# Second attention loop: scores in three PSUM banks, ten block turns in three banks, a round's scores issued last by TensorE

## The chip, the cores and the metric

The kernel runs on one core of one Trainium2 chip. The metric is the device time of one execution in microseconds (us); the time of a kernel is the median of its runs.

## The reference, cut to what matters

One encoder layer over 1024 positions of width 1024, in float32: a SwiGLU block, a hybrid mixer, a second SwiGLU block, a final norm. The change lies in the mixer's attention: 8 heads of 64 channels, queries in chunks of 64, each chunk seeing its own chunk and the 8 before it, with a clipped relative bias.

```python
# one chunk i of 64 queries; kb, vb are the keys and values of its own and the 8 previous chunks
s = einsum('bqhd,bkhd->bhqk', qc, kb) * sm_scale + bias
s = where(key_pos >= 0, s, NEG_INF)
p = softmax(s, axis=-1)
y = einsum('bhqk,bkhd->bqhd', p, vb)
...
y_conv = gate_b * causal_depthwise_conv(gate_c * xc, w_conv, b_conv)
y = concatenate([rms_norm(y_attn), rms_norm(y_conv)]) @ w_out
```

## The kernel before, in words

The positions are split into two halves of 512 (`mx` 0 and 1); `mixer(mx)` runs once for each, and each has an attention loop. All engines have in-order instruction lists written out by hand; semaphores tie them together. The change concerns the loop of `mx` 1, "loop 2".

Loop 2 has 4 query tiles of 128 (`qt`), each with 8 heads: 32 units `s`, taken in 16 rounds `r` of two units, `s = 2r` and `s + 1`. Each tile sees 5 key tiles, so a unit's scores are 128x640. What happens to a unit:

- TensorE, `score_pair` (L3229): the scores of two heads side by side, each head in its own half (64 rows) of the array. A head's 640 columns don't fit a PSUM bank (512), so a head takes a pair of banks, products of 512 and 128 columns; the two heads take `pair[0]` and `pair[1]`, four banks.
- VectorE, `scores` (L2619): adds the bias, writes the negated sum to `s_sb` (four buffers) and takes the row minimum `nmax`; two instructions, the second reads the accumulator.
- ScalarE, `softmax` (L1645): the exponential in place with its row sum.
- TensorE, `prob_mm` (L3253): turns the unit's 5 blocks, each in two halves, into two banks, `tpair`. Both units of a round use the same two banks, one after the other.
- ScalarE copies the turned blocks of even units to `pT` (`act_copy`, L1655), VectorE those of odd units (`probs`, L2636).
- TensorE, `value_pair` (L3274): the value products of a round's two heads into bank 7, a round later.

Four units of scores are ahead of the turns (`AHEAD`). TensorE's order in round r is: turn of unit s, value products of round r-1, turn of unit s+1, scores of units s+4 and s+5. The scores wait for `s_done` of all units before them, since there is one set of score banks.

Around it, per query tile: `y_recip` (L2649) takes 1/sum, `r_expand` (L1662) spreads it over 64 columns, `rrec_turn` (L3287) turns that into bank 6, `r_copy` (L1669) copies it to `ysq`, and `y_mul` (L2658) multiplies bank 7 by it into `ya`; `y_square` (L1676) squares it for the norm. Bank 7 is single: the first value products of the next tile (rounds 5, 9, 13) wait for `y_mul` of the tile before. In loop 2 before, VectorE has `y_mul` in rounds 4, 8, 12 ahead of that round's `scores`, and ScalarE has `r_copy` ahead of that step's `softmax`.

Into the same loop the convolution's norm is woven: four squares on ScalarE (L1629), added up by GpSimd (L1053), `norm_stats` (L2841) and `norm_spread` (L2863) on TensorE, `mean` (L1829) on VectorE, a power on GpSimd (L934), and the spread result copied to `rstd` by ScalarE (L1213) at step 7. `rrec_turn` of the first tile waits for that copy, because bank 6 holds the spread. Then `conv_first` (L2602, VectorE, steps 9, 13, 17, 21), `conv_part` (L1634, ScalarE), `conv_lo` (L1059, GpSimd), and the output weights' high parts (L1200, ScalarE) and low parts (`out_lo`, L1029, GpSimd). In the last two rounds TensorE starts the output projection (`early_out`).

The order of ScalarE's list in loop 2 is what the loop in this excerpt says (`early` is 2 there):

```python
for s in range(UNITS):
    qt = s // HEADS
    if by_act(mx, s):
        act_copy(s)
    ...
    if mx == 1 and s % HEADS == 0 and qt:
        r_copy(qt - 1)
    if s + early < UNITS:
        softmax(s + early)
    ...
    if mx == 1 and s == CONV_SPREAD[mx]:
        spread(NORM_CONV[mx], col(rstd, mx * T, T))
```

Of the kernel before, what the change touches and what calls it, by code (L numbers as in the profile page):

```python
# [120 lines left out]
def build(nc, xT, w_ada, c_row, small, w_f1i, w_f1o, w_mix, w_mo, w_f2i, w_f2o, bias_ext, out):  # L121
# [97 lines left out]
    rexp = [at("rexp", DA, F32, R_H + 28 * KB), sq]  # L219
# [4 lines left out]
    pT = at("pT", 3 * BANDW, F32, R_HID + 48 * KB)  # L224
    pT3 = at("pT3", BANDW, F32, R_HID + 80 * KB)
# [19 lines left out]
    with ctx:  # L245
        pair = [ctx.enter_context(nc.psum_tensor(f"pair{i}", [P, 1024], F32)) for i in range(4)]
# [137 lines left out]
        CONV_PART = [(12, 13, 15, 16), (12, 16, 20, 24)]  # L384
        OUT_SPLITS = [{6: 0, 7: 1, 10: 2, 14: 3, 26: 4}, {8: 0, 13: 1, 17: 2, 21: 3}]
# [16 lines left out]
        def spair(s):  # L402

            return pair[s % 2]
# [7 lines left out]
        def p_buf(mx, s, n):  # L412

            if mx == 0:
                return col(v_sb, (TT + s % 4 // 2 * 2) * DA + s % 2 * n, n)
            return col(pT, s % 4 * BANDW, n) if s % 4 < 3 else pT3[:, 0:n]
# [19 lines left out]
        def by_act(mx, s):  # L436

            return mx == 1 and s % 2 == 0

        def dve_copies(mx, s):  # L440

            return s // 2 + 1 if mx == 0 else ROUNDS + (s + 1) // 2

        def act_copies(s):

            return s // 2 + 1

        def t_half(mx, s, e, a, nb):

            c = e * 512 + ((s % 2) * nb * HD if mx == 0 else 0) + a * HD  # L450
            return tpair[:, c:c + HD]
# [463 lines left out]
        def _(pool):  # L915
# [87 lines left out]
            for mx in range(2):  # L1003
# [111 lines left out]
        def _(act):  # L1115
# [328 lines left out]
            for mx in range(2):  # L1444
# [203 lines left out]
                def act_copy(s):  # L1648

                    nb = key_tiles(mx, s // HEADS)  # L1650
                    g = UNITS * mx + s
                    act.wait_ge(t_mm, g + 1)
                    if s >= 4:
                        act.wait_ge(pv_mm, (g - 4) // 2 + 1)
                    nc.scalar.copy(by_halves(p_buf(mx, s, nb * P)), t_all(nb)).then_inc(pa_done, 1)  # L1655
# [27 lines left out]
                early = AHEAD if mx == 0 else 2  # L1683
                for s in range(early):
                    softmax(s)
                for s in range(UNITS):
                    qt = s // HEADS
                    if by_act(mx, s):
# [19 lines left out]
                    if mx == 1 and s % HEADS == 7:  # L1708
                        r_expand(qt)
# [68 lines left out]
        def _(dve):  # L1778
# [539 lines left out]
            for mx in range(2):  # L2318
# [286 lines left out]
                def scores(s):  # L2605
# [11 lines left out]
                    if s == 2 and mx == 1:  # L2617
                        dve.wait_ge(h_free, (KD - 1) * (mx + 1))
                    nc.vector.tensor_tensor_reduce(  # L2619
                        out=s_buf(mx, s, nb * P), in0=spair(s)[:, 0:nb * P],  # L2620
# [4 lines left out]
                def probs(s):  # L2625

                    qt = s // HEADS
                    nb = key_tiles(mx, qt)
                    g = UNITS * mx + s
                    n = 2 if mx == 0 else 1  # L2630
                    dve.wait_ge(t_mm, g + n)
# [893 lines left out]
```

## Time and profile before

| | us |
|---|---|
| median of 3 runs | 1788.25 |
| range of the runs | 1787.39 to 1788.95 |
| the profiled execution, time | 1789.81 |
| its span, first to last instruction | 1788.0 |
| TensorE busy in the span | 1748.9 (98%) |
| granted TensorE clock, mean | 0.995 |

Loop 2 is the stretch from about 1024.8 us to 1096.7 us of the span. TensorE's instructions are products (PE) and weight loads (PEld), which overlap. A row's "idle before" is the time in which the engine had nothing to do before that instruction, with the engine and line that ended it. A granted clock of 1.00 is 2.4 GHz, 0.50 is 1.2 GHz.

### The profile page before, as it was taken

How to read it: one execution, taken by the hardware profiler on the slowest of the kernel's cores; microseconds unless marked ns; L12 is line 12 of the kernel's file. 1: busy time of each engine (PE TensorE's matmuls, PEld its weight loads, DVE VectorE, ACT ScalarE, POOL GpSimd, SP SyncE). 2: the span in 40 equal slices, each digit the busy share in tenths (PEclk: the TensorE clock that was granted, in tenths of full speed). 3: DMA queues.
4: the chain of work that ended last, by engine and by line, in shares of the span. 5: the costliest groups of instructions: out<-in, count | busy, mean ns of one | idle time of the engine just before them, and what ended most of it. 6: DMA issues, size and time to landing. Idle time of an engine off the chain costs nothing.

```text
span 1788.0 us, 21910 instructions
## 1 busy us (share of the span) xinstructions
PE 1748.9 (98%) x8580; PEld 1435.4 (80%) x8580; DVE 1165.7 (65%) x1342; ACT 698.1 (39%) x899; POOL 503.6 (28%) x284
## 2 busy tenths in 40 slices
PE   6999999999999999999999989999999999999997
PEld 5888888888888888876788767888888888888886
DVE  7988766776787674547766566685544444477756
ACT  4443233333343443326434374443323332333442
POOL 1044555654100000305411241334445334210000
PEclk9999999999999999999999999999999999999999
DMA  8146655556957325531344310404323334575633
GB/s 354 33 152 217 221 181 173 163 201 219 349 207 251 96 77 178 176 107 48 106 131 141 120 46 29 150 26 133 107 89 100 100 100 137 191 288 204 223 94 115
DMA packets 86965, 269.66 MB, mean 151 GB/s; under 512 B 8288, under 2 KB 8416, under 8 KB 85344
## 3 DMA queue, kind: packets, MB, share of 16 engines
q1 hardware_dynamic: 82704, 260.94, 43.2%
q10 hardware_dynamic: 4176, 7.60, 1.1%
q8 instruction: 52, 0.85, 0.2%
q14 instruction: 33, 0.27, 0.0%
HBM read 215.55 MB, written 52.95 MB: 150 GB/s over the span
## 4 chain that ended last, share of the span: by engine, by line
PE 86%; issue 6%; DVE 5%; ACT 1%; POOL 1%; DMA 1%; DVEq 0%; SPq 0%; POOLq 0%; ACTq 0%
PE pair L2818 22%; PE pair L2820 22%; PE pair L2819 22%; PE pair L2812 5%; PE pair L2814 5%; PE pair L2813 5%; PE pair L3274 1%; PE pair L3229 1%; PE pair L3253 1%; DVE acc L1916 1%; DVE w_lo L1815 0%; DVE cb L1954 0%; DVE x L2701 0%; PE pair L2915 0%; ACT w_hi L1200 0%
## 5 line engine op out<-in xcount | busy, mean ns | idle before, releaser
L2818 PE MATMUL pair<-cb,w_hi 128*128 128x512 f32 x864 | 336.3, 389 | 0.8 <-DVE w_lo L1789 0.6
L2819 PE MATMUL pair<-cb,w_hi 128*128 128x512 f32 x864 | 336.1, 389 | 0.0
L2820 PE MATMUL pair<-cb,w_lo 128*128 128x512 f32 x864 | 336.1, 389 | 0.0
L2818 PE MATMUL pair<-h_hi,w_hi 128*128 128x512 f32 x824 | 322.1, 391 | 2.5 <-DVE h_lo L1926 2.1
L2819 PE MATMUL pair<-h_lo,w_hi 128*128 128x512 f32 x824 | 321.3, 390 | 0.0
L2820 PE MATMUL pair<-h_hi,w_lo 128*128 128x512 f32 x824 | 321.1, 390 | 0.0
L2818 PEld LDWEIGHTS pair<-cb,w_hi 128*128 128x128 f32 x864 | 162.2, 188 | 35.2 <-DVE w_lo L1789 1.0
L2819 PEld LDWEIGHTS pair<-cb,w_hi 128*128 128x128 f32 x864 | 162.2, 188 | 33.7
L2820 PEld LDWEIGHTS pair<-cb,w_lo 128*128 128x128 f32 x864 | 162.2, 188 | 33.6
L2818 PEld LDWEIGHTS pair<-h_hi,w_hi 128*128 128x128 f32 x824 | 155.1, 188 | 35.5 <-issue 2.1
L2820 PEld LDWEIGHTS pair<-h_hi,w_lo 128*128 128x128 f32 x824 | 155.1, 188 | 32.3
L2819 PEld LDWEIGHTS pair<-h_lo,w_hi 128*128 128x128 f32 x824 | 155.1, 188 | 31.9
L934 POOL TENSOR_TENSOR rinv<-var,mhalf 128x4 f32<-128x4 f32 x10 | 13.8, 1381 | 487.4 <-DVE var L1829 487.4
L1789 DVE TENSOR_TENSOR w_lo<-s_w,w_hi 128x1024 fp32r<-128x1024 f32 x60 | 92.7, 1546 | 87.9 <-ACT w_hi L1146 87.9
L1799 DVE TENSOR_TENSOR w_lo<-a,w_hi 128x1024 fp32r<-128x1024 f32 x84 | 97.3, 1158 | 78.8 <-ACT w_hi L1176 78.7
L1176 ACT CAST w_hi<-a 128x1024 fp32r<-128x1024 f32 x84 | 82.1, 977 | 168.5 <-PE pair L2820 156.3
L1789 DVE TENSOR_TENSOR w_lo<-ga,w_hi 128x1024 fp32r<-128x1024 f32 x64 | 91.0, 1422 | 84.5 <-ACT w_hi L1146 84.3
L945 POOL TENSOR_TENSOR s_w<-ua,ua 128x1024 f32<-128x1024 f32 x19 | 56.1, 2954 | 237.2 <-issue 216.5
L1815 DVE TENSOR_TENSOR w_lo<-raw,w_hi 128x1024 fp32r<-128x1024 f32 x59 | 73.8, 1256 | 72.6 <-ACT w_hi L1200 72.5
L1146 ACT CAST w_hi<-s_w 128x1024 fp32r<-128x1024 f32 x60 | 63.2, 1053 | 144.0 <-PE pair L2820 89.1
L1200 ACT CAST w_hi<-raw 128x1024 fp32r<-128x1024 f32 x70 | 72.8, 1046 | 96.1 <-PE pair L2814 65.4
L1146 ACT CAST w_hi<-ga 128x1024 fp32r<-128x1024 f32 x64 | 67.3, 1051 | 55.0 <-PE pair L2820 50.8
(293 smaller groups left out, 3202.4 us busy)
## 6 DMA issues: line engine op xcount, KB each, us to landing
raw<-hs SPq DMA_DIRECT2D x70, 512.0 KB, 3.7
ada_w<-w_ada SPq DMA_DIRECT2D x56, 512.0 KB, 4.0
raw<-w_mix SPq DMA_DIRECT2D x46, 512.0 KB, 3.7
hs<-tt SPq DMA_DIRECT2D x20, 1024.0 KB, 6.5
a<-w_f1o SPq DMA_DIRECT2D x30, 512.0 KB, 6.8
a<-w_f2o SPq DMA_DIRECT2D x30, 512.0 KB, 6.1
ga<-w_f1i SPq DMA_DIRECT2D x22, 512.0 KB, 4.5
ua<-w_f1i SPq DMA_DIRECT2D x22, 512.0 KB, 4.6
```

Source lines behind the costliest of these rows:

```text
L1146: nc.scalar.copy(col(w_hi, in_slot(F, c) * CW, CW), src[:]).then_inc(w_hi_done, 1)
L1176: nc.scalar.copy(col(w_hi, out_slot(F, q) * CW, w), col(src, a, w)).then_inc(w_hi_done, 1)
L1200: nc.scalar.copy(col(w_hi, mix_slot(n) * CW, CW), raw_chunk(n)).then_inc(w_hi_done, 1)
L1789: nc.vector.tensor_tensor(col(w_lo, o, CW), src[:], col(w_hi, o, CW).bitcast(F32), ALU.subtract).then_inc(w_ready, 1)
L1799: nc.vector.tensor_tensor(col(w_lo, o, w), col(src, a, w), col(w_hi, o, w).bitcast(F32), ALU.subtract).then_inc(w_ready, 1)
L1815: nc.vector.tensor_tensor(col(w_lo, o, CW), raw_chunk(n), col(w_hi, o, CW).bitcast(F32), ALU.subtract).then_inc(w_ready, 1)
L2812: nc.tensor.matmul(dst, lh, rh, start=first, stop=False)
L2813: nc.tensor.matmul(dst, lh, rl, start=False, stop=False)
L2814: return nc.tensor.matmul(dst, ll, rh, start=False, stop=last)
L2818: nc.tensor.matmul(dst, lh, rh, start=first, stop=False, skip_group_check=True)
L2819: nc.tensor.matmul(dst, lh, rl, start=False, stop=False, skip_group_check=True)
L2820: return nc.tensor.matmul(dst, ll, rh, start=False, stop=False, skip_group_check=True)
```

## The change

In loop 2 a round's scores take three banks: the even unit's 640 columns start at bank 0, the odd unit's end with bank 2, so that both use part of bank 1. For that the products are cut as 128, 512, 512 and 128 columns, and the last waits for the first on a semaphore. The two units of a round are turned together, 10 blocks in two halves, into banks 3, 4 and 5 (`prob_pair`); bank 3 takes four of these halves, and the last two wait for the first two. The turned blocks leave PSUM in three copies: bank 4 by ScalarE (512 columns), banks 5 and 3 by VectorE (512 and 256 columns).

TensorE's order in round r becomes: turns of both units, value products of round r-1, what stands between, scores of units s+4 and s+5. ScalarE's `softmax` stands four units ahead of its copies instead of two; so `softmax(s + 4)` now stands ahead of `r_copy` at steps 8, 16, 24 and ahead of the `rstd` copy at step 7. VectorE takes `y_mul` after the round's `scores` instead of before them, and `y_recip` at step 4 of a tile. `r_expand` of loop 2 gets its own buffer and moves to step 6. The high parts of the output weights, `conv_part` and GpSimd's list are placed anew. What is written for `mx` 0 keeps its order.

```diff
-rexp = [at("rexp", DA, F32, R_H + 28 * KB), sq]
+rexp = [at("rexp0", DA, F32, R_H + 28 * KB), at("rexp1", DA, F32, R_HID + 85 * KB)]
...
+pT = [at("pT0", 2 * BANDW, F32, R_HID + 48 * KB), at("pT1", 2 * BANDW, F32, R_HID + 80 * KB)]
...
+    quad = ctx.enter_context(nc.psum_tensor("quad", [P, 2048], F32))
+    pair = [quad[:, 0:1024], quad[:, 1024:2048]]
+    pair += [ctx.enter_context(nc.psum_tensor(f"pair{i}", [P, 1024], F32)) for i in (2, 3)]
...
-    CONV_PART = [(12, 13, 15, 16), (12, 16, 20, 24)]
-    OUT_SPLITS = [{6: 0, 7: 1, 10: 2, 14: 3, 26: 4}, {8: 0, 13: 1, 17: 2, 21: 3}]
+    CONV_PART = [(12, 13, 15, 16), (10, 14, 18, 22)]
+    OUT_SPLITS = [{6: 0, 7: 1, 10: 2, 14: 3, 26: 4}, {9: 0, 13: 1, 17: 2, 21: 3}]
...
+    def spair(mx, s, n):
+        if mx == 0:
+            return pair[s % 2][:, 0:n]
+        return quad[:, 0:n] if s % 2 == 0 else quad[:, 3 * 512 - n:3 * 512]
...
+        return col(pT[s // 2 % 2], s % 2 * BANDW, n)
...
+    def turned_count(mx, s):
+        return s + 1 if mx == 0 else UNITS + 3 * (s // 2) + 2 + s % 2
+    def dve_copies(mx, r):
+        return r + 1 if mx == 0 else ROUNDS + 2 * (r + 1)
+    def t_half(mx, j, e, nb):
+        if mx == 0:
+            return bank[4 + e][:, j * HD:(j + 1) * HD]
+        if e == 0:
+            return bank[4][:, j * HD:(j + 1) * HD] if j < 8 else bank[3][:, (j - 6) * HD:(j - 5) * HD]
+        return bank[3][:, j * HD:(j + 1) * HD] if j < 2 else bank[5][:, (j - 2) * HD:(j - 1) * HD]
...
+    def heads_out(r, start, dims):
+        t = pT[r % 2]
+        return bass.AP(t[:].tensor, t[:].offset + start, [list(t[:].ap[0])] + dims)
...
-                out_lo(0)
...
+                out_lo(0)
+                conv_lo(1)
...
-                conv_lo(1)
-                out_lo(2)
...
+                out_lo(2)
+                conv_lo(3)
...
-                conv_lo(3)
...
+            def act_copy(r):
+                act.wait_ge(t_mm, turned_count(mx, 2 * r + 1))
+                if r >= 2:
+                    act.wait_ge(pv_mm, ROUNDS * mx + r - 1)
+                nc.scalar.copy(heads_out(r, 0, [[P, 8], [1, HD]]), bank[4][:].rearrange("p (j i) -> p j i", i=HD))\
+                    .then_inc(pa_done, 1)
...
-            early = AHEAD if mx == 0 else 2
-            for s in range(early):
+            for s in range(AHEAD):
...
-                    act_copy(s)
-                if mx == 0 and s % HEADS == 5:
+                if mx == 1 and s % 2 == 0:
+                    act_copy(s // 2)
+                if s % HEADS == 5 + mx:
...
+                if s + AHEAD < UNITS:
+                    softmax(s + AHEAD)
...
-                if s + early < UNITS:
-                    softmax(s + early)
...
-                if mx == 1 and s % HEADS == 7:
-                    r_expand(qt)
...
-                dve.wait_ge(s_mm, g + 1)
+                dve.wait_ge(s_mm, g + 1 if mx == 0 else UNITS + 3 * (s // 2 + 1))
...
-                    dve.wait_ge(t_mm, g - AHEAD + 1)
+                    dve.wait_ge(t_mm, turned_count(mx, s - AHEAD))
...
+                    out=s_buf(mx, s, nb * P), in0=spair(mx, s, nb * P),
...
+            def probs(r):
+                nb = key_tiles(mx, 2 * r // HEADS)
+                dve.wait_ge(t_mm, turned_count(mx, 2 * r + 1))
+                if r >= 2:
+                    dve.wait_ge(pv_mm, ROUNDS * mx + r - 1)
...
+                if mx == 0:
+                    nc.vector.tensor_copy(by_halves(p_buf(mx, 2 * r, 2 * nb * P)), t_all(2 * nb)).then_inc(pt_done, 1)
+                else:
+                    nc.vector.tensor_copy(heads_out(r, 2 * P + HD, [[P, 8], [1, HD]]),
+                                          bank[5][:].rearrange("p (j i) -> p j i", i=HD)).then_inc(pt_done, 1)
+                    nc.vector.tensor_copy(heads_out(r, HD, [[8 * P - HD, 2], [P, 2], [1, HD]]),
+                                          bank[3][:, 0:4 * HD].rearrange("p (a j i) -> p a j i", a=2, i=HD))\
+                        .then_inc(pt_done, 1)
...
-                if mx == 1 and s % HEADS == 6:
-                    y_recip(s // HEADS)
-                probs(s + mx)
-                if mx == 1 and s and s % HEADS == 0:
-                    y_mul(s // HEADS - 1)
+                probs(r)
...
-                if mx == 0 and s and s % HEADS == 0:
+                if s and s % HEADS == 0:
...
-                if mx == 0 and s % HEADS == 4:
+                if s % HEADS == 4:
...
+                for e, a, b in ((0, 0, nb), (1, 0, nb)) if mx == 0 else ((1, 0, 1), (0, 0, 4), (1, 1, 5), (0, 4, 5)):
+                    if mx == 1 and (e, a) == (0, 4):
+                        pe.wait_ge(s_mm, UNITS + 3 * (s // 2) + 1)
+                    rows = slice(e * HD, (e + 1) * HD)
+                    mm = nc.tensor.matmul(spair(mx, s + e, nb * P)[:, a * P:b * P], q_sb[rows, q0 + hp * P:q0 + (hp + 1) * P],
+                                          k_sb[rows, c0 + a * P:c0 + b * P], start=True, stop=True)
+                    if b == nb or a == 0 and e == mx:
+                        mm.then_inc(s_mm, 1)
+            def copied(r):
+                if mx == 1:
+                    pe.wait_ge(pa_done, r + 1)
+                pe.wait_ge(pt_done, dve_copies(mx, r))
+            def prob_pair(r):
+                s = 2 * r
...
+                nb = key_tiles(mx, s // HEADS)
+                copied(r - 1) if r else pe.wait_ge(yc_done, KA * mx + 2)
+                for h in range(2):
+                    pe.wait_ge(p_done, g + h + 1)
+                    for a in range(nb):
+                        if mx == 1 and h * nb + a == 8:
+                            pe.wait_ge(t_mm, UNITS + 3 * r + 1)
+                        for e in range(2):
+                            rows = slice(e * HD, (e + 1) * HD)
+                            mm = nc.tensor.transpose(t_half(mx, h * nb + a, e, nb),
+                                                     s_buf(mx, s + h, nb * P)[rows, a * P:(a + 1) * P], ident[rows, rows])
+                        if a == nb - 1 or mx == 1 and h * nb + a == 1:
+                            mm.then_inc(t_mm, 1)
...
-                copied(s)
-                copied(s + 1)
+                copied(r)
...
-                prob_mm(s)
...
-                    prob_mm(s + 1)
-                    if s + AHEAD < UNITS:
-                        score_pair(s + AHEAD)
+                prob_pair(r)
+                if mx == 0 and s + AHEAD < UNITS:
+                    score_pair(s + AHEAD)
...
-                if mx == 1 and r == 0:
-                    score_pair(AHEAD)
-                if mx == 1:
-                    prob_mm(s + 1)
...
-                if mx == 1 and r and s + AHEAD < UNITS:
+                if mx == 1 and s + AHEAD < UNITS:
...
+                rrec_turn(TT - 1)
...
-                rrec_turn(TT - 1)
```

## Rows read from the trace of the kernel before

**Rows 1.** The page, busy time by engine: us, share of span, instructions.
```profile
PE 1748.9 (98%) x8580; PEld 1435.4 (80%) x8580; DVE 1165.7 (65%) x1342; ACT 698.1 (39%) x899; POOL 503.6 (28%) x284
```

**Rows 2.** Busy time by stretch; after the engines: granted clock, DMA share, GB/s.
```profile
1024.80:1044.20 19.40, 15.17 (x177) 11.93 (x176) 9.35 (x21) 11.35 (x24) 6.99 (x11) 0.82 0.16 52
1044.20:1095.40 51.20, 46.80 (x612) 35.65 (x610) 35.08 (x67) 37.75 (x75) 18.85 (x14) 1.00 0.15 43
1095.40:1130.00 34.60, 34.60 (x173) 28.57 (x173) 22.61 (x30) 14.16 (x19) 4.98 (x5) 1.00 0.32 104
```

**Rows 3.** Waits of loop 2 (1024 to 1100): total us, times, longest.
```profile
PE pair L3253 <- DVE pT L2636: 4.1, 3, 1.6
PE pair L3253 <- ACT pT L1655: 3.2, 2, 2.3
...
PE pair L2841 <- POOL acc L1053: 0.9, 1, 0.9
```

**Rows 4.** Timeline of undisturbed rounds: start us, us, engine, line, operation.
```profile
1053.25 1.31 PE L3274 MATMUL pair<-pT,v_sb 128*64 128x128 f32 x20
...
1054.49 0.52 PE L3253 MATMUL pair<-ident,s_sb 64*128 64x64 f32 x10
...
1054.77 0.60 ACT L1634 CAST y_hi<-tmp 128x512 fp32r<-128x512 f32 x1
...
1054.85 1.30 PE L3229 MATMUL pair<-k_sb,q_sb 64*128 64x512 f32 x8
...
1056.03 0.52 PE L3253 MATMUL pair<-ident,s_sb 64*128 64x64 f32 x10
...
1056.19 0.82 DVE L2619 CUSTOM_DVE_ANT_0 s_sb<-pair,bias 128x640 f32<-128x640 f32 x1 [0.30 <-PE pair L3229]
...
1056.48 1.31 PE L3274 MATMUL pair<-pT,v_sb 128*64 128x128 f32 x20
1056.94 0.08 DVE L2619 DVE_READ_ACCUMULATOR2_ANT nmax<- 128x1 f32 x1
...
1057.62 0.83 ACT L1645 ACTIVATE s_sb<-s_sb,nmax 128x640 f32<-128x640 f32 x1
...
1058.45 0.81 ACT L1645 ACTIVATE s_sb<-s_sb,nmax 128x640 f32<-128x640 f32 x1
```

**Rows 5.** Timeline where the first tile is closed (rounds 3 to 5).
```profile
1044.29 1.35 PE L3229 MATMUL pair<-k_sb,q_sb 64*128 64x512 f32 x8
1044.39 0.59 ACT L1213 COPY rstd<-pair 128x512 f32<-128x512 f32 x1 [0.63 <-PE pair L2863]
...
1046.57 0.59 ACT L1669 COPY ysq<-pair 128x512 f32<-128x512 f32 x1
...
1049.01 0.68 DVE L2658 TENSOR_TENSOR ya<-pair,ysq 128x512 f32<-128x512 f32 x1
...
1049.84 1.31 PE L3274 MATMUL pair<-pT,v_sb 128*64 128x128 f32 x20
```

**Rows 6.** Timeline at two of TensorE's waits in rounds 7 to 9.
```profile
1057.22 2.36 POOL L1029 TENSOR_TENSOR w_lo<-raw,w_hi 128x1024 fp32r<-128x1024 f32 x1 [0.48 <-ACT w_hi L1200]
...
1057.68 2.45 DVE L2602 SCALAR_TENSOR_TENSOR qsq<-yc,sm,rstd 128x512 f32<-128x512 f32 x1
...
1061.08 0.53 PE L3253 MATMUL pair<-ident,s_sb 64*128 64x64 f32 x10 [1.55 <-DVE pT L2636]
...
1066.76 0.75 DVE L2602 SCALAR_TENSOR_TENSOR tmp<-yc,sm,rstd 128x512 f32<-128x512 f32 x1
...
1067.69 0.52 PE L3253 MATMUL pair<-ident,s_sb 64*128 64x64 f32 x10 [0.88 <-ACT pT L1655]
```

**Rows 7.** Stretches around a fall of the clock, columns as in rows 2.
```profile
831.00:834.40 3.40, 1.84 (x24) 1.20 (x26) 2.18 (x8) 3.40 (x11) 1.92 (x2) 1.00 0.00 0
834.40:837.80 3.40, 3.40 (x20) 2.56 (x19) 1.22 (x6) 2.17 (x9) 3.40 (x3) 0.51 0.03 7
...
1035.80:1042.60 6.80, 6.03 (x38) 4.87 (x40) 2.38 (x6) 1.99 (x5) 0.72 (x1) 0.50 0.00 0
```

More of the change, by code:

```diff
@@ L245, in build @@
     with ctx:
-        pair = [ctx.enter_context(nc.psum_tensor(f"pair{i}", [P, 1024], F32)) for i in range(4)]
+        quad = ctx.enter_context(nc.psum_tensor("quad", [P, 2048], F32))
+        pair = [quad[:, 0:1024], quad[:, 1024:2048]]
+        pair += [ctx.enter_context(nc.psum_tensor(f"pair{i}", [P, 1024], F32)) for i in (2, 3)]
         bank = [pair[i // 2][:, (i % 2) * 512:(i % 2 + 1) * 512] for i in range(8)]
@@ L415, in p_buf @@
                 return col(v_sb, (TT + s % 4 // 2 * 2) * DA + s % 2 * n, n)
-            return col(pT, s % 4 * BANDW, n) if s % 4 < 3 else pT3[:, 0:n]
+            return col(pT[s // 2 % 2], s % 2 * BANDW, n)
         def bias_at(mx, h):
@@ L434, in y_step @@
             return (TT + 2) * mx + i + 1
[L436 to L451, printed above, removed]
+        def turned_count(mx, s):
[8 more added lines that the diff above has]
+            return bank[3][:, j * HD:(j + 1) * HD] if j < 2 else bank[5][:, (j - 2) * HD:(j - 1) * HD]
         def t_all(blocks):
             return tpair[:].rearrange("p (e c) -> p e c", e=2)[:, :, 0:blocks * HD].rearrange("p e (b i) -> p e b i", i=HD)
+        def heads_out(r, start, dims):
+            t = pT[r % 2]
+            return bass.AP(t[:].tensor, t[:].offset + start, [list(t[:].ap[0])] + dims)
         def by_halves(dst):
@@ L1646, in softmax @@
                                          accum_out=rsum[:, r:r + 1]).then_inc(p_done, 1)
[L1648 to L1655, printed above, removed]
+                def act_copy(r):
[4 more added lines that the diff above has]
+                        .then_inc(pa_done, 1)
                 def r_expand(qt):
@@ L2619, in scores @@
                     nc.vector.tensor_tensor_reduce(
-                        out=s_buf(mx, s, nb * P), in0=spair(s)[:, 0:nb * P],
+                        out=s_buf(mx, s, nb * P), in0=spair(mx, s, nb * P),
                         in1=col(bias, bias_at(mx, h) + bias_cols(mx) - nb * P, nb * P),
@@ L3224, in score_pair @@
                     c0 = hp * S + (keys_end - nb) * P
-                    for a in range(0, nb * P, 512):
-                        w = min(512, nb * P - a)
-                        for e in range(2):
-                            rows = slice(e * HD, (e + 1) * HD)
-                            mm = nc.tensor.matmul(spair(s + e)[:, a:a + w], q_sb[rows, q0 + hp * P:q0 + (hp + 1) * P],
-                                                  k_sb[rows, c0 + a:c0 + a + w], start=True, stop=True)
-                            if a + w == nb * P:
-                                mm.then_inc(s_mm, 1)
@@ L3234, in copied @@
-                def copied(s):
-                    if by_act(mx, s):
-                        pe.wait_ge(pa_done, act_copies(s))
-                    else:
-                        pe.wait_ge(pt_done, dve_copies(mx, s))
-                def prob_mm(s):
-                    qt = s // HEADS
-                    g = UNITS * mx + s
-                    nb = key_tiles(mx, qt)
-                    pe.wait_ge(p_done, g + 1)
-                    if mx == 0:
-                        copied(s - 2) if s >= 2 else pe.wait_ge(yc_done, 2)
-                    else:
-                        copied(s - 1) if s else pe.wait_ge(yc_done, KA + 2)
-                    for a in range(nb):
-                        for e in range(2):
-                            rows = slice(e * HD, (e + 1) * HD)
-                            mm = nc.tensor.transpose(t_half(mx, s, e, a, nb), s_buf(mx, s, nb * P)[rows, a * P:(a + 1) * P],
-                                                     ident[rows, rows])
-                    mm.then_inc(t_mm, 1)
+                    for e, a, b in ((0, 0, nb), (1, 0, nb)) if mx == 0 else ((1, 0, 1), (0, 0, 4), (1, 1, 5), (0, 4, 5)):
[6 more added lines that the diff above has]
+                            mm.then_inc(s_mm, 1)
```

15 lines of the change are left out of this document (removed).

## The prediction

> **What bounds the kernel now.** I read the page's busy times first: TensorE works in 98% of the span [rows 1], so what the change is worth is what it does to TensorE's own idle time and to the length of its products. Then busy time by stretch, to find where TensorE waits. In the first part of loop 2 it works 15.17 of 19.40 us at a mean clock of 0.82; in the second part, from the scores of round 3 on, 46.80 of 51.20 us at 1.00; behind the loop 34.60 of 34.60 [rows 2]. So a time that is won or lost in the loop is carried to the end one for one, and at most the loop's idle time can be won.
>
> Then the list of waits, to see what ends them. Turns wait for VectorE's copies (4.1 us, three times) and ScalarE's (3.2 us, twice), and `norm_stats` for GpSimd's sums [rows 3]. Last the timeline. An undisturbed round is TensorE's alone: value products to the next turn 1.24 us (1053.25 to 1054.49), turn to scores 0.36, scores to the next turn 1.18, turn to value products 0.45, together 3.23 us [rows 4]. The waits of the second part are the 4.40 us that rows 2 leave: 1.55 us before 1061.08 and 0.88 before 1067.69 are two of them [rows 6], and the first comes a second time, since VectorE's 4.1 us are three waits of which the longest is 1.6.
>
> **The first part stays.** `norm_stats` stands ahead of round 2's scores in both kernels and waits for GpSimd's four sums, which the change doesn't touch; TensorE was waiting for the last of them already [rows 3]. From there to round 3's scores the order is the same: scores, `mean`, power, `norm_spread`, scores. Loop 1 keeps its order and its sizes. I count nothing up to 1044.29, where those scores start [rows 5]. Both loops are level there.
>
> **A round of products: nothing.** A round still has 20 turned halves, value products and scores. Turning twice in a row takes 0.36 + 0.45 us, as before in two places; value products to scores I set at the 1.24 of value products to turn; scores to turn 1.18 as before [rows 4]. The two new waits of TensorE on its own products are for work issued several products earlier; I take 0, at most the 0.15 us from VectorE's end at 1049.69 to TensorE's start at 1049.84 [rows 5]. The narrow products no longer run beside each other; if each ran alone, scores would last 1.18/5 = 0.24 us longer (128 of 640 columns). I take 0, since the two heads use different halves of the array as before.
>
> **Copies: hidden.** ScalarE copies 512 instead of 640 columns (0.59 us, the duration of L1669 [rows 5]). VectorE copies 512 and 256; from L2658, 0.68 us for 512 [rows 5], less than another 0.68 for 256, so 0.7 to 1.4 in all. With two scores of 0.75 us each (1056.19 to 1056.94 [rows 4]) that is at most 2.9 of the round's 3.23 us. The cover ends where VectorE has more to do, below.
>
> **New wait A, once.** The copy of `rstd` now stands behind `softmax` of units 10 and 11 on ScalarE's list, and their scores are issued after `norm_spread`. `rrec_turn` of tile 0 waits for that copy. From the start of round 3's scores: 1.34 us to VectorE's first score (1054.85 to 1056.19), 0.83 to its minimum (1056.19 to the end of 1056.94 + 0.08), 0.15 for the hop, two exponentials of 0.83 (1057.62 to 1058.45) [rows 4], the copy 0.59 and a hop of 0.15 [rows 5]: 4.72 us. TensorE meanwhile issues the scores (1.18) and the turns (0.81), 1.99. It waits 2.73. Before, that copy ran at 1044.39, beside the scores [rows 5].
>
> **New wait B, three times.** The first value products of tiles 1, 2, 3 (rounds 5, 9, 13) wait for `y_mul`, since bank 7 is single. Before, `y_mul` ended at 1049.69 and the value products started at 1049.84: just in time [rows 5]. Now `y_mul` stands behind the round's scores on VectorE, and needs `r_copy`, which stands behind `softmax(s + 4)` on ScalarE, which needs those same scores, which TensorE issues last in the round. From their start: 1.34 + 0.83 + 0.15 + 0.83 as above, `r_copy` 0.59, hop 0.15, `y_mul` 0.68, hop 0.15 [rows 4, 5]: 4.72 us against the same 1.99 of cover. Each waits 2.73. A and B are 4 x 2.73 = 10.9 us.
>
> **Tight rounds.** Each turn now needs ScalarE's copy of the round before, and that copy stands behind two exponentials of scores issued two rounds earlier. Where `conv_part` lies between them (rounds 5 and 9): value products 1.24, to the score 1.34, 0.83, 0.15, exponential 0.83, `conv_part` 0.60, exponential 0.83, copy 0.59, 0.15 = 6.56, against TensorE's 1.24 + 1.18 + 0.81 + 1.24 + 1.18 = 5.65: 0.91 us, twice, 1.8 [rows 4, 5]. The third thing is `conv_first` on VectorE: it took 2.45 us instead of 0.75 where GpSimd's `out_lo` (2.36 us from 1057.22) was running, and that ended in a wait of 1.55 [rows 6].
>
> The Trainium skill, "SBUF — State Buffer", section "Who interferes with whom", says that a VectorE instruction with two SBUF inputs and a GpSimd one that reads SBUF block each other, and that the one that starts first keeps the other out for its whole length. This case agrees: 2.45 us against 0.75. By it the new order of GpSimd's list helps only where `out_lo` starts later than `conv_first`, and four hits would give a sum 4.7 us above the one below, none 1.55 us below it.
>
> I can't place `conv_first` against `out_lo` to a microsecond after so many shifts. Two hits as before, each half hidden, cost 2 x 0.78 = 1.55; the bounds are none (0) and two in full (3.1). Tight rounds together: 3.3, from 0 to 4.9.
>
> **What goes.** All idle time of the second part is replaced, so the old 4.40 us is taken off [rows 2].
>
> **The clock.** In loop 1, 1.56 us of idle time in the 3.40 us from 831.0 was followed by 3.40 us at a granted clock of 0.51 (1.2 GHz); loop 2's first waits were followed by 6.8 us at 0.50 [rows 7]. The second part has waits of 1.55 us and kept 1.00 [rows 2, 6]. The four new waits of 2.73 us lie above both, so I expect the clock to fall behind most of them. A fall of 3.4 us costs nothing where TensorE waits anyway, and 1.7 us where its products fill it. Behind each wait stand value products and scores that the next chain hangs on, so I take 1.0 us each, 4.0 in all, from 0 to 6.8.
>
> **Sum.** 10.9 + 3.3 - 4.4 + 4.0 = 13.8 us. Against the profiled execution, 1789.81 us (span 1788.0 and 1.8 around it), that gives 1803.6; the median of the runs shown is 1.56 lower, 1788.25, and so is my forecast: 1802. What is moved and costs nothing: `r_expand` and `y_recip` start earlier, with their own buffer, and `rrec_turn` follows a full round later; the weights' high and low parts are placed by the same steps within a round or two, and `early_out`, which needs them, stands in rounds 14 and 15.
>
> **The rivals.** Times are against 1788.25; 0.2% of it, 3.6 us, is about what a measurement of this kernel can tell from no change.
>
> 1. The waits come, but the clock stays at 1.00: 13.8 - 4.0 = 9.8, 1798. For it: the second part kept 1.00 with waits of 1.55 us; against it: rows 7. Chance 0.17.
> 2. The waits come and the narrow score products run alone: ten scores from round 4 on at 0.24, 2.4 more, 1804.5. For it: the widths no longer match in time; against it: the different halves of the array. Chance 0.13.
> 3. Faster: the chain from scores to `y_mul` fits under scores and turns. Place: the value products of rounds 5, 9, 13. Then A and B are nothing and 3.3 - 4.4 = -1.1 us remain, or -4.4 without tight rounds too, 1784. It decides from the point where the chain is below 1.99 us; the first score's minimum alone comes after 1.34 + 0.83 = 2.17. Chance of a gain over 0.2%: 0.05.
> 4. No change: the three waits of B are hidden by half and the clock stays, so that new and old waits balance (1.4 + 3 x 0.6 + 1.2 = 4.4). Chance 0.05.
>
> **How the numbers follow.** My forecast, waits and falls of the clock, has 0.60. Its own range: 10.9 - 4.4 with 0 to 4.9 and 2 to 6.8, so 1797 to 1806. The range for 8 in 10 takes in rival 1 without tight rounds (10.9 - 4.4 = 6.5, 1794.7) and rival 2 with the clock's full price (2.4 + 13.8 + 2.8 = 19, 1807): 1794.5 to 1807.5. Slower by over 0.2%: 0.60 + 0.17 + 0.13 = 0.90; the same 0.05; faster 0.05.
>
> **What would show it.** In the changed kernel's trace: a wait of some 2.7 us before the first `rrec_turn` (L3287's successor) ended by ScalarE's `rstd` copy, and three of the same size before value products, ended by `y_mul`; granted clock near 0.5 behind them; the stretch up to round 3's scores as long as before; an undisturbed round at 3.2 us; scores still 1.18 us to what follows. The prediction is wrong if value products wait under 1 us for `y_mul`, if the clock stays at 1.00 through the second part, or if a round without extras is much shorter than 3.2 us.

## The result: slower by 0.7%, and the profile after

The changed kernel takes 1803.22 us (median of 4 runs, 1798.80 to 1805.25) against 1788.60 us (4 runs of the kernel before, 1787.39 to 1789.77): a recorded ratio of 1.0072, 95% interval 1.0055 to 1.0089 (the two medians alone give 1.0082). The profiled execution is the fastest of the four, 1798.80 us, span 1797.0. The part up to round 3's scores is 1042.41 - 1023.02 = 19.39 us long, before it was 1044.29 - 1024.84 = 19.45. Busy time by stretch (columns as in rows 2), with loop 2 cut at the same two places:

```profile
1023.02:1042.41 19.39, 15.37 (x177) 12.89 (x177) 10.26 (x25) 9.90 (x21) 6.96 (x11) 0.82 0.17 52
1042.41:1103.91 61.50, 49.02 (x609) 40.36 (x608) 35.67 (x78) 36.45 (x75) 17.95 (x14) 0.94 0.12 36
1103.91:1138.00 34.09, 34.09 (x171) 28.17 (x171) 21.60 (x29) 13.16 (x18) 4.46 (x4) 1.00 0.30 101
```

First part and end are as they were [rows 2]; the second part is 61.50 us long in place of 51.20. TensorE is idle in it for 12.48 us in place of 4.40, and busy for 2.2 us longer, at a mean clock of 0.94 in place of 1.00. That is 10.3 us more in this part, while the two profiled executions differ by 9.0: the new one reached loop 2 1.8 us earlier, of which more under "Not settled" below. The waits of loop 2 from round 3's scores on (total us, times, longest; rows 3 had none of the first two):

```profile
PE pair L3276 <- DVE ya L2665: 7.5, 3, 2.6
...
PE pair L3289 <- ACT rstd L1220: 2.7, 1, 2.7
...
PE pair L3255 <- ACT pT L1660: 2.3, 4, 0.6
```

These are wait B (value products for `y_mul`), wait A (`rrec_turn` for the copy of `rstd`) and the tight rounds. The timeline at the second wait B shows the whole chain:

```profile
1069.26 1.35 PE L3232 MATMUL quad<-k_sb,q_sb 64*128 64x128 f32 x8
...
1070.68 0.82 DVE L2622 CUSTOM_DVE_ANT_0 s_sb<-quad,bias 128x640 f32<-128x640 f32 x1 [1.71 <-PE quad L3232]
...
1071.55 0.83 ACT L1652 ACTIVATE s_sb<-s_sb,nmax 128x640 f32<-128x640 f32 x1 [1.50 <-DVE nmax L2622]
...
1072.38 0.56 ACT L1675 COPY ysq<-pair 128x512 f32<-128x512 f32 x1
...
1072.97 0.69 DVE L2665 TENSOR_TENSOR ya<-pair,ysq 128x512 f32<-128x512 f32 x1 [0.71 <-ACT ysq L1675]
...
1073.81 1.31 PE L3276 MATMUL pair<-pT,v_sb 128*64 128x128 f32 x20 [2.58 <-DVE ya L2665]
```

From the scores' start to the value products it takes 1073.81 - 1069.26 = 4.55 us, of which scores and turns cover 4.55 - 2.58 = 1.97. `r_copy` doesn't wait for its own input here: it starts when the exponential ahead of it on ScalarE is done. The clock fell twice in the second part of this execution, behind wait A and behind the first wait B:

```profile
1042.41:1048.54 6.13, 3.47 (x51) 3.06 (x52) 2.51 (x6) 2.69 (x6) 0.00 (x0) 1.00 0.00 1
1048.54:1051.95 3.41, 3.41 (x28) 2.69 (x26) 0.29 (x1) 0.00 (x0) 0.00 (x0) 0.50 0.02 5
1051.95:1055.37 3.42, 1.04 (x25) 0.93 (x23) 2.71 (x7) 2.84 (x7) 0.00 (x0) 1.00 0.00 0
1055.37:1058.78 3.41, 3.41 (x22) 2.69 (x20) 0.87 (x2) 1.36 (x2) 1.19 (x2) 0.50 0.00 0
```

### The profile page after: what moved, and what is told of

It reads as the page before. It is cut to its first block, busy times and chain, and to the rows that moved or that the text cites. A ratio compares the mean times of both kernels' runs of the same rounds, so it can differ in the third digit from the quotient of the medians.

```text
span 1797.0 us, 21882 instructions
## 1 busy us (share of the span) xinstructions
PE 1749.5 (97%) x8580; PEld 1440.2 (80%) x8580; DVE 1168.4 (65%) x1358; ACT 696.4 (39%) x899; POOL 503.3 (28%) x284
## 4 chain that ended last, share of the span: by engine, by line
PE 89%; DVE 4%; issue 4%; ACT 2%; DMA 1%; POOL 0%; DVEq 0%; SPq 0%; POOLq 0%; ACTq 0%
PE quad L2821 13%; PE quad L2823 13%; PE quad L2822 13%; PE pair L2821 10%; PE pair L2823 10%; PE pair L2822 10%; PE quad L2815 2%; PE pair L2815 2%; PE quad L2817 2%; PE quad L2816 2%; PE pair L2817 2%; PE pair L2816 2%; PE quad L3232 2%; PE pair L3276 1%; PE pair L3255 1%
## 5 line engine op out<-in xcount | busy, mean ns | idle before, releaser
L2821 PE MATMUL quad<-cb,w_hi 128*128 128x512 f32 x528 | 205.5, 389 | 0.6 <-DVE w_lo L1792 0.6
L2823 PE MATMUL quad<-cb,w_lo 128*128 128x512 f32 x528 | 205.4, 389 | 0.0
L2822 PE MATMUL quad<-cb,w_hi 128*128 128x512 f32 x528 | 205.4, 389 | 0.0
L2821 PE MATMUL pair<-h_hi,w_hi 128*128 128x512 f32 x428 | 167.1, 390 | 1.0 <-DVE x L2708 1.0
L2823 PE MATMUL pair<-h_hi,w_lo 128*128 128x512 f32 x428 | 166.5, 389 | 0.0
L2822 PE MATMUL pair<-h_lo,w_hi 128*128 128x512 f32 x428 | 166.5, 389 | 0.0
L2821 PE MATMUL quad<-h_hi,w_hi 128*128 128x512 f32 x396 | 154.9, 391 | 2.3 <-DVE h_lo L1929 2.3
L2822 PE MATMUL quad<-h_lo,w_hi 128*128 128x512 f32 x396 | 154.5, 390 | 0.0
L2823 PE MATMUL quad<-h_hi,w_lo 128*128 128x512 f32 x396 | 154.5, 390 | 0.0
L2821 PE MATMUL pair<-cb,w_hi 128*128 128x512 f32 x336 | 130.8, 389 | 0.3 <-DVE cb L1942 0.3
L2822 PE MATMUL pair<-cb,w_hi 128*128 128x512 f32 x336 | 130.7, 389 | 0.0
L2823 PE MATMUL pair<-cb,w_lo 128*128 128x512 f32 x336 | 130.7, 389 | 0.0
```

The costliest lines, as they stand in the source:

```text
L2821: nc.tensor.matmul(dst, lh, rh, start=first, stop=False, skip_group_check=True)
L2822: nc.tensor.matmul(dst, lh, rl, start=False, stop=False, skip_group_check=True)
L2823: return nc.tensor.matmul(dst, ll, rh, start=False, stop=False, skip_group_check=True)
```

## The experiments

The theory: the loss is one of order. At each tile's end, and once for `rstd`, a short piece of work stands behind the next scores in the lists of ScalarE and VectorE, and TensorE issues these scores last, so only 1.99 us of products lie between them and the product that waits. The rival: it is the banks, since all three turn banks have to be copied before the next turns.

Each row is compared with runs of the kernel before on the same chip. "Idle" is TensorE's idle time from round 3's scores to the last value products, in the profiled execution (length less busy time of that stretch). "Low" is the mean time per run at the lower clock, 2 x (1 - mean clock) x span, with the two levels 1.0 and 0.5 of rows 7; the clock is printed to 0.001, so one run's figure comes in steps of 3.6 us. It counts the whole execution and not loop 2 alone: the 18.3 us of the profiled execution of before are 3.4 in loop 1, 6.8 in loop 2's first part and 8.1 at the very end, where TensorE has nothing left to do. Idle is left blank where the order of TensorE puts the scores elsewhere in the round. The row of before has 21 runs made beside the first four experiments, and the profiled one. The changed kernel itself has only its four runs, 1798.80 to 1805.25 us, so a difference from its 1803.2 is good to some 3 us.

| kernel | median us (runs) | ratio to before, 95% interval | idle us | low us |
|---|---|---|---|---|
| before | 1789.36 (22) | 1 | 4.40 | 16.3 |
| after | 1803.22 (4) | 1.0072, 1.0055 to 1.0089 | 12.48 | 29.7 |
| tile end early | 1793.13 (11) | 1.0021, 1.0012 to 1.0030 | 8.5 | 17.6 |
| `rstd` early | 1796.98 (5) | 1.0040, 1.0026 to 1.0054 | 9.7 | 24.4 |
| both early | 1789.66 (11) | 1.0002, 0.9993 to 1.0011 | 6.1 | 14.6 |
| old banks, tile end late | 1796.86 (5) | 1.0043, 1.0029 to 1.0057 | 10.0 | 23.0 |
| both and others early | 1784.55 (11) | 0.9981, 0.9972 to 0.9990 | 2.5 | 13.3 |
| `r_copy` later | 1805.49 (4) | 1.0098, 1.0083 to 1.0113 | 14.4 | 35.2 |
| scores first | 1783.27 (8) | 0.9970, 0.9959 to 0.9980 | | 12.5 |
| scores first, splits early | 1779.84 (5) | 0.9952, 0.9939 to 0.9966 | | 10.7 |
| old banks, scores first | 1823.66 (5) | 1.0194, 1.0180 to 1.0208 | | 48.8 |
| splits early | 1797.53 (5) | 1.0051, 1.0038 to 1.0065 | 10.5 | 23.7 |
| `conv_part` early | 1798.69 (5) | 1.0056, 1.0043 to 1.0070 | 12.0 | 23.7 |
| old banks, splits early | 1786.20 (11) | 0.9982, 0.9973 to 0.9991 | 1.0 | 17.2 |

**Tile end early.** In the changed kernel, loop 2:

```diff
+                    if mx == 1 and s % HEADS == 0 and qt:
+                        r_copy(qt - 1)
                     if s + AHEAD < UNITS:
                         softmax(s + AHEAD)
-                    if mx == 1 and s % HEADS == 0 and qt:
-                        r_copy(qt - 1)
...
+                    if mx == 1 and s and s % HEADS == 0:
+                        y_mul(s // HEADS - 1)
                     if s + AHEAD < UNITS:
                         scores(s + AHEAD)
                         scores(s + AHEAD + 1)
-                    if s and s % HEADS == 0:
+                    if mx == 0 and s and s % HEADS == 0:
                         y_mul(s // HEADS - 1)
```

> The changed kernel with r_copy ahead of the round's two softmaxes on ScalarE and y_mul ahead of the round's scores on VectorE, as before the change. Order theory (waits B are the tile-end work standing behind the next scores in two in-order lists): the three waits of 2.4 to 2.6 us before the first value products of tiles 1, 2 and 3 go (7.5 us), but r_copy now lengthens the stretch between ScalarE's copy and the next exponentials, where y_square and a weight split already stand, so waits of 1 to 2 us appear before turns; net 4.0 us from the waits, and up to two falls of the clock less (1.2 each): 1797, between 1795 and 1800. Bank theory (the loss is that all three turn banks must be copied before the next turns, and scores come last): those waits only move to other instructions, 1801 to 1805.

1793.1: 10.1 us less than the changed kernel, more than the 4 to 6 expected and below the range. By its waits it came out as expected: B is gone, A stays, and turns wait for ScalarE.

```profile
PE pair L3257 <- ACT pT L1660: 5.8, 5, 1.6
PE pair L3291 <- ACT rstd L1220: 2.7, 1, 2.7
```

That is 4.0 us less idle. Most of the rest goes with the clock: 12.1 us less at the lower level on average, where I had counted two falls of 3.4. At the 0.36 us each that is worked out below, 12.1 us are 4.4 of the other 6.1.

**`rstd` early.** `spread` moves from step 7 to step 6, ahead of the softmax:

```diff
+                    if mx == 1 and s == CONV_SPREAD[mx] - 1:
+                        spread(NORM_CONV[mx], col(rstd, mx * T, T))
                     if s + AHEAD < UNITS:
                         softmax(s + AHEAD)
...
-                    if mx == 1 and s == CONV_SPREAD[mx]:
-                        spread(NORM_CONV[mx], col(rstd, mx * T, T))
```

> The changed kernel with the one copy of rstd put on ScalarE's list ahead of the softmax of unit 10. Order theory: wait A (2.66 us before the first rrec_turn) goes, nothing takes its place, and the fall of the clock behind it with it: 2.7 to 3.9 us less, 1799.3 to 1800.5. Bank theory: 1803, since the turns would wait in its place. A third view, that the next wait (for the first y_mul) grows by as much because both hang on the same scores: 1803 too, but with that wait at 4 us or more.

1797.0, 2.3 us below the order theory's range. Wait A is gone from the list, and the three waits B stay as they were, so the third view falls:

```profile
PE pair L3276 <- DVE ya L2665: 7.8, 3, 2.6
```

**Both early** is the two edits together.

> Both edits: what is left of the change are the banks, the two turns in a row, the split copies and the scores at the end of the round. Order theory: waits A and B gone, new waits before turns of 1 to 2 us from ScalarE's list, 6.3 us less by the waits and up to three falls of the clock less: 1793.3, between 1792 and 1797, so still above the kernel before. If the rest of the change costs nothing at all: 1788.6. Bank theory: 1801 to 1805.

1789.7, level with the kernel before (1.0002), below the order theory's 1792 to 1797 and nearest to the view that the rest costs nothing. So banks, double turns, split copies and scores at the round's end cost nothing that shows once the order is put back, and the rival falls; the 1.7 us of idle time above the old kernel's lie at the edge of what is measured. The waits that are left:

```profile
PE pair L3257 <- ACT pT L1660: 5.9, 5, 1.6
```

**Old banks, tile end late.** The converse: in the kernel before, `r_copy` goes behind the softmax and `y_mul` behind the scores, in the same way.

> The kernel before the change, with only the order of the two lists changed: r_copy behind the softmax on ScalarE, y_mul behind the scores on VectorE. Order theory: the first value products of tiles 1, 2 and 3 wait some 2 us each for y_mul also in the old banks; 5.4 us more than before by the waits, and one or more falls of the clock (1.2 each): 1794 to 1798. Bank theory: the old banks have room for this order, 1788.6, at most 1791.

1796.9. The order alone makes waits of the same kind in the old banks, 3 x 2.0 us beside the waits that the old kernel had (rows 3 count one more of each of the other two, from the first part):

```profile
PE pair L3272 <- DVE ya L2658: 5.9, 3, 2.0
PE pair L3251 <- DVE pT L2636: 3.1, 2, 1.6
PE pair L3251 <- ACT pT L1655: 0.9, 1, 0.9
```

**Both and others early.** On top of both edits, what ScalarE has in a round besides (`more`: `y_square`, the weight split and `conv_part` of a step) goes ahead of the exponentials:

```diff
+                    if mx == 1 and s >= KA and s % 2 == 0:
+                        more(s)
+                        more(s + 1)
                     if s + AHEAD < UNITS:
                         softmax(s + AHEAD)
...
```

> The kernel with both edits of the run before (r_copy, y_mul and rstd early), and ScalarE's y_square, weight splits and conv_part of a round's two units put right behind the copy, ahead of the two softmaxes. If what is left in that kernel (waits of 1.61, 1.00, 1.61, 1.00 and 0.66 us before turns, 5.9 in all) comes from these standing between two softmaxes, they shrink by about 3.8 us and the clock is as in that kernel: 1786, between 1785 and 1788. If it comes from the copies of the three turn banks themselves: 1789.7 as it was.

1784.6, the first view, a little below its range; the waits shrank by 3.7 us, where it had 3.8. What is left, put down to ScalarE's copies:

```profile
PE pair L3266 <- ACT pT L1660: 2.2, 4, 0.9
```

**`r_copy` later.** In the changed kernel `s % HEADS == 0` becomes `s % HEADS == 1` for `r_copy`, so that it stands behind the second exponential of the round too.

> The changed kernel with r_copy behind the second softmax of the round as well. Order theory, by dose: the chain from scores to y_mul is one exponential (0.83 to 0.93 us) longer, so the three waits B go from 2.4 to 2.6 us to some 3.3 to 3.5 us each: 2.5 to 2.8 us more, and up to one fall of the clock: 1803.2 becomes 1805.7 to 1807.5. If the waits hang on the banks or on VectorE's copies instead: 1803.

1805.5. Each wait B grew by about one exponential, from 2.38 to 2.58 us to 3.4, while A stayed:

```profile
PE pair L3276 <- DVE ya L2665: 10.2, 3, 3.4
PE pair L3289 <- ACT rstd L1220: 2.7, 1, 2.7
```

The time grew by 2.3 us, a little under the 2.5 expected, which four runs of each kernel can't tell from none; it is the waits that carry this experiment. Two tight waits went in exchange (1.4 us are left).

**Scores first.** The changed kernel with both lists as the change left them:

```diff
                     prob_pair(r)
-                    if mx == 0 and s + AHEAD < UNITS:
+                    if s + AHEAD < UNITS:
                         score_pair(s + AHEAD)
                     if mx == 1 and s % HEADS == 0 and s:
                         rrec_turn(s // HEADS - 1)
                     if r:
                         value_pair(r - 1)
                     between(s)
                     between(s + 1)
-                    if mx == 1 and s + AHEAD < UNITS:
-                        score_pair(s + AHEAD)
```

> The changed kernel with one thing moved: a round's scores are issued right behind its turns, ahead of rrec_turn and the value products, in place of last; both lists stay as the change left them. Cover theory (waits A and B exist because only scores and turns, 1.99 us, lie between a round's scores and the products that wait for their chain of 4.4 to 4.7 us): now value products lie there too, so the waits shrink to under 1 us each, the second part keeps its clock, and one wait of the first part is filled with scores: 1783 to 1787, faster than the kernel before. If the two lists' order alone makes the loss, whatever TensorE's order: about 1803. If early scores must wait for VectorE's minima of the scores ahead: waits before scores of 1 to 2 us in every second round, 1795.

1783.3: faster than the kernel before. Neither wait A nor wait B is left:

```profile
PE quad L3232 <- DVE nmax L2622: 1.5, 4, 0.6
PE pair L3255 <- ACT pT L1660: 0.5, 2, 0.2
```

So the late places in the lists cost here only because TensorE issues the scores last.

**Scores first, splits early.** In addition, on ScalarE, the weight split and `conv_part` of a step (`splits`) go ahead of the exponentials:

```diff
+                    if mx == 1 and s % 2 == 0:
+                        splits(s)
+                        splits(s + 1)
                     if s + AHEAD < UNITS:
                         softmax(s + AHEAD)
...
```

> The kernel with scores first, and ScalarE's weight splits and conv_part also ahead of the round's softmaxes. If ScalarE's list still ends waits of turns there (0.6 and 0.4 us, twice each): 1 to 2 us below the kernel with scores first alone. If those waits are gone there or come from VectorE: no difference.

1779.8, 3.4 us below scores first, more than the 1 to 2 expected, and 0.48% below the kernel before: the best version here. One kind of wait is left behind round 3:

```profile
PE quad L3240 <- DVE nmax L2630: 0.9, 2, 0.4
```

**Old banks, scores first.** In the kernel before, `score_pair` of every round goes right behind the round's first turn.

> The kernel before the change, with the move that made the changed kernel faster: a round's scores right behind its first turn, ahead of rrec_turn and the value products. View one (the move does it, the banks don't matter): some 4 us faster, 1784 to 1786. View two (it is the three turn banks that allow it): in the old kernel VectorE's copy of the second turn stands ahead of the minima on its list, and that turn is behind the value products, so scores issued earlier are no earlier read; the next scores then wait for those minima and the next turns for copies, 1.0 to 1.6 us and 1.2 us in most rounds: slower, 1800 to 1807.

1823.7: the second view, and beyond its range. The expected waits are there, ten of each between 1040 and 1112 us of the span (in the whole loop, which ends at 1131 here, 13 of each, 25.7 us):

```profile
PE pair L3229 <- DVE nmax L2619: 9.6, 10, 1.5
PE pair L3253 <- DVE pT L2636: 9.5, 10, 1.0
```

What I had left out is the clock: 32.5 us more at the lower level than before. So the move pays together with the changed kernel's banks and its two turns in a row, and not without; no run takes these two apart.

**Splits early.** The ScalarE edit of the best version in the changed kernel, its scores last.

> The changed kernel, its scores last as it has them, with ScalarE's weight splits and conv_part alone put ahead of the round's softmaxes. Tight rounds (four waits of 0.56 to 0.58 us before turns, 2.27 in all): where conv_part between the two exponentials is the cause, they shrink to 0 to 0.3 each, while waits A and B stay at 2.4 to 2.7: 1.2 to 2.3 us less, 1801 to 1802. Where VectorE's conv_first beside GpSimd's out_lo (1.78 us against 0.74) is the cause, they stay: 1803.

1797.5. A and B are as before, the four tight waits are gone, as the first view had it, and the time is below both views:

```profile
PE pair L3284 <- DVE ya L2673: 7.8, 3, 2.6
PE pair L3297 <- ACT rstd L1220: 2.7, 1, 2.7
```

Of the 5.7 us less, idle time is 1.9, and 6.0 us less at the lower level, at 0.36 each, are 2.2. This doesn't tell the two causes apart: `out_lo` follows the weight split, and `conv_first` took 0.70 to 0.74 us here, so that it met no `out_lo`.

**`conv_part` early.** Only `conv_part` goes ahead of the exponentials.

> The changed kernel with conv_part alone ahead of the round's softmaxes on ScalarE; the weight splits stay behind them. If two of the four tight waits (0.58 us before the turns of rounds 7 and 11) come from conv_part between the exponentials, and the other two (0.56 us, rounds 8 and 12) from conv_first running 1.78 us beside GpSimd's out_lo: the first two go, the other two stay, 1.15 us less in all, 1802. If conv_part is the cause of all four: none left, 1801. If out_lo comes earlier or later by this move and misses conv_first, its 0.74 us and the absence of the other two waits show in the trace together.

1798.7, below the 1801 and 1802 of the views: the idle time is only 0.5 us less, so the rest is the clock (6.0 us less at the lower level) and the spread of the runs. Two of the four waits are gone, and two stay, at 0.73 us. But the `conv_first` ahead of just those turns (rounds 8 and 12) takes 0.70 us. First the waits, then `conv_first` (ns, least, middle and most, first and last start):

```profile
PE pair L3257 <- ACT pT L1660: 1.5, 2, 0.7
```

```profile
L2607 DVE SCALAR_TENSOR_TENSOR qsq<-yc,sm,rstd x2: 701/702/702, 1063.9 to 1081.0; 128x512 f32<-128x512 f32 x2
```

So a wait in rounds 8 and 12 doesn't need the collision. In the timeline there, ScalarE's weight split is what stands ahead of the copy that they wait for:

```profile
1064.83 1.03 ACT L1207 CAST w_hi<-raw 128x1024 fp32r<-128x1024 f32 x1
...
1065.77 0.57 ACT L1660 COPY pT<-pair 128x512 f32<-128x512 f32 x1
...
1066.39 0.27 PE L3257 MATMUL pair<-ident,s_sb 64*128 64x64 f32 x1 [0.73 <-ACT pT L1660]
```

In the changed kernel itself these two waits ended otherwise. First its round 7, then round 8:

```profile
1062.12 0.56 ACT L1660 COPY pT<-pair 128x512 f32<-128x512 f32 x1
...
1062.70 2.37 POOL L1036 TENSOR_TENSOR w_lo<-raw,w_hi 128x1024 fp32r<-128x1024 f32 x1
...
1062.74 0.27 PE L3255 MATMUL pair<-ident,s_sb 64*128 64x64 f32 x1 [0.58 <-ACT pT L1660]
...
1063.84 1.78 DVE L2605 SCALAR_TENSOR_TENSOR qsq<-yc,sm,rstd 128x512 f32<-128x512 f32 x1
...
1065.68 0.58 ACT L1660 COPY pT<-pair 128x512 f32<-128x512 f32 x1
...
1066.15 0.41 DVE L2641 COPY pT<-quad 128x256 f32<-128x256 f32 x1
...
1066.65 0.24 PE L3255 MATMUL pair<-ident,s_sb 64*128 64x64 f32 x1 [0.56 <-ACT pT L1660]
```

In round 7 the turn starts 0.06 us after ScalarE's copy ends (1062.12 + 0.56 to 1062.74). In round 8 it starts 0.39 us after ScalarE's copy, but 0.09 after VectorE's second copy (1066.15 + 0.41 to 1066.65), which stands behind the long `conv_first`. So VectorE's copy ended this wait, though the view names ScalarE's; round 12 shows the same 0.09 and 0.4. By these rows the collision cost TensorE some 0.3 us in each of the two waits, the distance between the two copies' ends, and the rest is ScalarE's. With `conv_part` early TensorE comes to these turns earlier, because the waits of rounds 7 and 11 are gone, and so waits 0.73 us for ScalarE alone.

**Old banks, splits early.** The same ScalarE edit in the kernel before.

> The kernel before the change, with ScalarE's weight splits and conv_part ahead of the round's softmaxes, as in the fastest kernel so far. If this part of the gain needs nothing of the change, the waits of 1.55 and 0.88 us behind conv_first shrink: 4 us less at most, 1785. If in the old kernel, where a softmax runs only two units ahead, the exponentials are what turns wait for, then they come later and new waits of 0.4 to 1 us before turns balance what is won: 1788 to 1790.

1786.2, 3.0 us less, between the two views. By the waits it is the first view: 1.0 us of idle time is left of 4.40, and two waits for exponentials, as the second view has them, are 0.5 us of it. This part of the best version's gain of 8.8 us needs nothing of the change; the other 5.8 (each against the kernel before on its own chip) came only with its turns and banks and the scores first.

## Why the prediction was right

The forecast was 1802.0, the median is 1803.2, and the time comes from the steps that were named. That it came within 1.2 us is in part luck, since two errors cancel: the waits were set 1.7 us too long (14.2 for 12.5 of idle time), and the clock's share about 0.8 too small.

- **The first part stays, copies hidden, a round of products costs nothing:** 19.39 us against 19.45. VectorE's two copies take 0.68 and 0.41 us, where 0.7 to 1.4 was set for both. In an undisturbed round, scores to turns take 1.18 us, turns to value products 0.71, value products to scores 1.25: 3.14, where 3.23 was set. Scores to turns is unchanged, so the narrow products don't run alone and rival 2 is out:

```profile
1075.06 1.34 PE L3232 MATMUL quad<-k_sb,q_sb 64*128 64x512 f32 x7
1076.24 0.22 PE L3255 MATMUL quad<-ident,s_sb 64*128 64x64 f32 x1
...
1076.95 1.31 PE L3276 MATMUL pair<-pT,v_sb 128*64 128x128 f32 x20
1078.20 1.34 PE L3232 MATMUL quad<-k_sb,q_sb 64*128 64x128 f32 x6
```

- **Wait A:** 2.66 us, set at 2.73. **Waits B:** 2.38, 2.58 and 2.58. The chain is 4.55 us where I set 4.72 (the hop to ScalarE is 0.04 and the one from `r_copy` to `y_mul` 0.03, not 0.15; the first score starts after 1.42 us, not 1.34), the cover 1.97 where I set 1.99. A and B are 10.2 us; 10.9 were set. Taking either away took its waits away, and a longer list made B longer by one exponential.
- **Tight rounds:** 2.27 us, set at 3.3. The half with `conv_part` holds (0.58 and 0.57 us, set at 0.91 each). The half with the collision (0.56 us each, set at 0.78) holds in part. `conv_first` did run 1.78 us beside `out_lo`, twice, against 0.74 alone, and VectorE's copy behind it ended the two waits; but only some 0.3 us of each come from it. The rest is a term that the prediction put at nothing: the weight split on ScalarE's list, which makes the same turns wait 0.73 us where there is no collision (`conv_part` early). The rule of the Trainium skill, "SBUF — State Buffer", section "Who interferes with whom", fits the instruction's length in this trace as it did before the change [rows 6]: `out_lo` had started first, at 1062.70, and `conv_first` ended after it.
- **What goes:** the 4.40 us of old idle time. In full: 12.48 - 4.40 = 8.1.
- **The clock:** 4.0 us for four falls. The profiled execution shows two, in which the products took 49.02 us in place of 46.80, 1.1 us a fall. It is the run with the highest mean clock of the four: they were at the lower level for 29.7 us on average, 13.4 more than the kernel before. Over all runs of the 14 kernels, a run that was 1 us longer at the lower level than its kernel's mean took 0.36 us longer. By this the clock's share is 13.4 x 0.36 = 4.8 us, an estimate, since the idle time is that of one execution and no run holds the clock still; with 8.1 of waits the sum is 12.9 of the 13.5 us between the means (1802.6 and 1789.1). Rival 1 would have needed 1798 and a clock of 1.00 in the second part; only the fastest run comes near that time, and its clock fell twice.
- **Rival 3** (the chain fits under its cover) needed a chain below 1.99 us. It is out for this kernel, but scores first makes it true from the other side, by a longer cover: 1783.3, near the 1784 of rival 3.

Not settled: which waits the clock falls behind. Behind wait A it fell in the changed kernel and not with the tile end early, at 2.66 and 2.67 us; with the tile end late in the old banks it fell behind two of three waits of 1.96. Loop 1, whose order no edit changed, shows it most plainly. In both profiled executions TensorE has the same two waits there, of 0.72 and 0.86 us. The clock fell behind them in the kernel before [rows 7], which the prediction took as a sign for loop 2, and it didn't fall in the changed kernel. First before, then after, 829 to 835 us and 834.4 to 837.8 us of the span:

```profile
829.00:835.00 6.00, 4.42 (x57) 2.96 (x56) 4.56 (x15) 6.00 (x18) 3.86 (x5) 0.95 0.00 0
834.40:837.80 3.40, 3.40 (x20) 2.56 (x19) 1.22 (x6) 2.17 (x9) 3.40 (x3) 0.51 0.03 7
```

```profile
829.00:835.00 6.00, 4.42 (x64) 3.01 (x58) 4.56 (x13) 5.96 (x18) 4.01 (x4) 1.00 0.00 0
834.40:837.80 3.40, 3.40 (x24) 2.64 (x22) 1.23 (x6) 1.96 (x8) 3.40 (x3) 1.00 0.02 7
```

The changed kernel's execution was 0.2 us ahead at these waits and 1.8 us at the start of loop 2. So an execution can gain or lose such a fall where nothing was changed. The average price above is an estimate over many runs; a single fall can't be placed from these rows.

## What to carry to other kernels

When work moves down an in-order list, count the chain from the point where the instructions ahead of it get their input, and compare it with what the waiting engine still has to issue; here the waits were set at 2.73 us and came out at 2.38 to 2.66, one exponential more in the chain made them 3.4 as worked out, and a longer cover removed them. Where such a wait shows, look first at the place where the waiting engine issues the start of the chain: moving the scores up gave 20 us, moving both lists back gave 13.6. A layout that loses with one order can be what allows a better one, so try the orders before dropping the layout.

## What the runs showed that was not expected

- Removing waits gave more than the waits: 4.0 us less idle time went with 10.1 us less time (tile end early), while the time at the lower clock fell from 29.7 to 17.6 us a run. In the changed kernel's sum above, 8.1 us of waits go with 4.8 us of clock.
- Short waits lower the clock too: in the old banks with scores first, 26 waits of at most 1.5 us, 25.7 us in all, went with 48.8 us a run at the lower level; the changed kernel's 12.5 us of idle time behind round 3's scores, in waits of up to 2.7, with 29.7. The waits of up to 1.55 us in the second part before had left the clock at 1.00 [rows 2, 6], and I had not counted on many short ones in a row.
- A VectorE instruction that ran 1.78 us in place of 0.74 beside GpSimd cost TensorE only some 0.3 us of that one, because ScalarE's copy was late by almost as much. And the view put the wait down to ScalarE: where an instruction waits for two engines, compare its start with the end of both.
